# Opening of an eight-core encoder trunk: contiguous pieces of the first two weight units, and another order of the first roundings

### What does this kernel compute?

```python
def rms_norm(x, g):
    xf = x.astype(jnp.float32)
    y = xf * lax.rsqrt(jnp.mean(xf * xf, axis=-1, keepdims=True) + EPS)
    return (y * g.astype(jnp.float32)).astype(x.dtype)
...
def gmlp_mixer(hn, w_in, b_in, ln_g, ln_b, w_s, b_s, w_out):
    bsz, seq, _ = hn.shape
    z = jax.nn.gelu(hn @ w_in + b_in)
    u, v = jnp.split(z, 2, axis=-1)
    ...
    return gated @ w_out
...
def reference(x, ...):
    h = x
    for layer in range(DEPTH):
        ...
        hn = rms_norm(h, norm_mix_pre[layer])
        if layer < N_A_LAYERS:
            mix = gmlp_mixer(hn, ...)
        else:
            mix = swa_sink_mixer(hn, k_band, v_band, ...)
        h = h + rms_norm(mix, norm_mix_post[layer])
        ff = swiglu(rms_norm(h, norm_ffn_pre[layer]), f_w_gate_up[layer], f_w_down[layer])
        h = h + rms_norm(ff, norm_ffn_post[layer])
    return h
```

### What does the change do?

The first two units lie in memory piece by piece, and each piece (256 KB for unit 0, 512 KB for unit 1) is a transfer with a semaphore of its own; before, unit 0 came in two halves and unit 1 in one. ScalarE squares all own columns before it rounds x. TensorE runs 16 warming transposes instead of 20 ahead of the first slab, and takes the high passes of two quarters before the low pass of the first. VectorE scales the halo before it makes the low parts of x, and makes the low parts of the third and fourth quarters before those of x's second half. Unit 2 comes ahead of the bias.

```diff
--- before.py
+++ after.py
@@ -117,7 +117,7 @@
 
 
 WARM_START = 26
-WARM_ROWS = 20
+WARM_ROWS = 16
 BUSY_NORM = 11
 BUSY_PROBS = 11
 BUSY_SECOND = 2
@@ -312,7 +312,7 @@
     loaded = [sem(f"loaded{r}") for r in range(NR + NR_MORE + NR_FIRST)]
     w_hi, w_lo, unit_done = sem("w_hi"), sem("w_lo"), sem("unit_done")
 
-    first_loaded = sem("first_loaded")
+    first_loaded = [sem(f"first_loaded{e}") for e in range(len(EARLY))]
     piece_hi, piece_lo = sem("piece_hi"), sem("piece_lo")
     x_loaded = {t: sem(f"x_loaded_{t}") for t in tiles}
     b_loaded, b_rounded, b_split, b_zeroed, bias_first = [
@@ -443,10 +443,11 @@
                     sp.wait_ge(w_lo, split(before) + 1)
                 sp.dma_start(raw[r][:, :], weights[i]).then_inc(loaded[r], 16)
 
-            def load_first():
-                for e, landed in enumerate((first_loaded, loaded[0])):
-                    c = slice(e * UNIT // 2, (e + 1) * UNIT // 2)
-                    sp.dma_start(raw[0][:, c], weights[0, :, c]).then_inc(landed, 16)
+            def load_piece(u, p):
+                n = PIECES[u]
+                landed = loaded[u] if p == n - 1 else first_loaded[EARLY.index((u, p))]
+                rows_of = weights[u, p * P // n:(p + 1) * P // n, :].rearrange("r (a c) -> (r a) c", a=n)
+                sp.dma_start(raw[u][:, piece(u, p)], rows_of).then_inc(landed, 16)
 
             def load_spatial():
 
@@ -464,8 +465,10 @@
 
             sp.dma_start(h_own[:, :], x_own).then_inc(x_loaded["o"], 16)
             sp.dma_start(h_halo[:, :], x_halo).then_inc(x_loaded["h"], 16)
-            load_first()
-            for i in range(1, UNITS):
+            for u, n in PIECES.items():
+                for p in range(n):
+                    load_piece(u, p)
+            for i in range(len(PIECES), UNITS):
                 if i == NR + NR_FIRST:
                     load_spatial()
                 if i == NR + 4:
@@ -685,9 +688,8 @@
                         own_pass(XS, 0, WH, 0, [own[p]], BANK, first=0)
                         pe.wait_ge(x_lo, x_before(0, "o", 0) + p + 1)
                         own_pass(XS, 1, WH, 0, [own[p]], BANK)
-                        if p % 2 == 0:
-                            pe.wait_ge(*piece_of(0, p, w_lo, piece_lo))
-                            own_pass(XS, 0, WL, 0, [own[p]], BANK)
+                    pe.wait_ge(*piece_of(0, 2 * h, w_lo, piece_lo))
+                    own_pass(XS, 0, WL, 0, [own[2 * h]], BANK)
                     x_there(0, "h")
                     halo_pass(WH, 0, halo[2 * h:2 * h + 2], BANK, first=0)
                     pe.wait_ge(*piece_of(0, 2 * h + 1, w_lo, piece_lo))
@@ -1123,7 +1125,7 @@
                 nc.scalar.activation(halo, halo, ACT.Gelu_apprx_tanh, scale=h_rstd["h"][:, 0:1]).then_inc(act_halo, 1)
 
             def hi_piece(u, p):
-                act.wait_ge(first_loaded if (u, p) in ((0, 0), (0, 1)) else loaded[u], 16)
+                act.wait_ge(loaded[u] if p == PIECES[u] - 1 else first_loaded[EARLY.index((u, p))], 16)
                 c = piece(u, p)
                 nc.scalar.activation(WH[u][:, c], raw[u][:, c], ACT.Copy).then_inc(piece_of(u, p, w_hi, piece_hi)[0], 1)
 
@@ -1155,9 +1157,8 @@
             act.wait_ge(b_zeroed, 1)
             for q in range(B_PARTS):
                 act.dma_start(b_raw[32 * q:32 * q + B_SLABS, :], b_slabs).then_inc(b_loaded, 16)
-            square_h(0, "o", [0])
+            square_h(0, "o")
             xt_hi(0, "o", 0)
-            square_h(0, "o", [1])
             hi_piece(0, 0)
             hi_piece(0, 1)
             xt_hi(0, "h", 0)
@@ -1167,8 +1168,8 @@
             hi_piece(1, 0)
             hi_piece(1, 1)
             square_h(0, "h")
+            hi(2)
             round_bias()
-            hi(2)
             round_factors()
             slab_factors(0)
             slab_factors(1)
@@ -1477,18 +1478,18 @@
             nc.vector.memset(f(b_sum[:, :]), 0.0).then_inc(b_zeroed, 1)
             for h in range(2):
                 nc.vector.memset(f(b_scale[h][:, :]), 0.0).then_inc(s_zeroed, 1)
+            scale_xt_halo(0)
             xt_lo(0, "o", 0)
-            scale_xt_halo(0)
             lo_piece(0, 0)
             xt_lo(0, "h", 0)
             lo_piece(0, 1)
-            xt_lo(0, "o", 1)
             lo_piece(0, 2)
             lo_piece(0, 3)
+            xt_lo(0, "o", 1)
             lo_piece(1, 0)
             lo_piece(1, 1)
+            lo(2)
             split_bias()
-            lo(2)
             split_factors()
             for i in range(len(PIECES) + 1, NW):
                 lo(i)
@@ -1759,6 +1760,8 @@
         gate_up_units(gate_up[0]), ffn_down_units(down[0]), kv, in_units(w_q), down_units(w_o),
         gate_up_units(gate_up[1]), ffn_down_units(down[1])])
     assert weights.shape == (UNITS, P, UNIT)
+    for u, n in PIECES.items():
+        weights[u] = weights[u].reshape(P, n, UNIT // n).transpose(1, 0, 2).reshape(P, UNIT)
     mix_pre, mix_post = np.asarray(norm_mix_pre), np.asarray(norm_mix_post)
     ffn_pre, ffn_post = np.asarray(norm_ffn_pre), np.asarray(norm_ffn_post)
     gains = np.stack([mix_pre[0], ffn_pre[0], np.asarray(kv_norm), mix_pre[1], ffn_pre[1],
```

### What does the profiler show before the change?

The page is one execution under the profiler, slowest core; times in us unless marked ns, Lnnn a source line. Parts: engine busy times, 40 slices in busy tenths (PEclk is TensorE's granted clock), DMA queues, the critical chain, the costliest instruction groups (busy, mean ns, idle before and its releaser), DMA issues.

```text
span 447.0 us, 5380 instructions; the slowest of 8 cores (445.3 to 447.0 us)
## 1 busy us (share of the span) xinstructions
PE 436.5 (98%) x2054; PEld 350.6 (78%) x2054; DVE 339.7 (76%) x368; ACT 281.2 (63%) x339; POOL 31.2 (7%) x53
## 2 busy tenths in 40 slices
PE   8899999999999999999999999999999999999994
PEld 7688887777887787888888888877767788888883
DVE  2859689998646969666767645379887999999882
ACT  3788655554346787566565553385866987778751
POOL 3202020000010600000000000040000100000000
PEclk9999999999999999999999999999999999999998
DMA  8999979865642499866655656620899899999941
GB/s 198 340 345 335 327 267 266 298 224 191 207 180 94 158 290 301 287 235 229 241 188 196 239 226 244 225 95 0 248 309 350 308 309 329 348 338 345 345 160 47
DMA packets 16957, 110.19 MB, mean 247 GB/s; under 512 B 2506, under 2 KB 2506, under 8 KB 4388
## 3 DMA queue, kind: packets, MB, share of 16 engines
q1 hardware_dynamic: 16740, 109.78, 72.2%
q10 hardware_dynamic: 192, 0.07, 0.1%
HBM read 109.32 MB, written 0.52 MB: 246 GB/s over the span
## 4 chain that ended last, share of the span: by engine, by line
PE 85%; DVE 6%; DMA 4%; ACT 3%; issue 1%; POOL 0%; SPq 0%; DVEq 0%; POOLq 0%; ACTq 0%
PE ps L586 55%; PE ps L593 22%; DMA raw<-weights 4%; DVE WL L1333 2%; PE ps L740 2%; DVE XS L1350 1%; PE ps L742 1%; PE ps L718 1%; PE ps L755 1%; ACT WH L1035 1%; PE ps L887 1%; PE ps L752 1%; ACT prob L1287 1%; ACT XS L1087 1%; PE ps L955 0%
## 5 line engine op out<-in xcount | busy, mean ns | idle before, releaser
L1333 DVE TENSOR_TENSOR WL<-raw,WH 128x2048 fp32r<-128x2048 f32 x94 | 214.1, 2288 | 50.5 <-ACT WH L1035 49.7
L1035 ACT ACTIVATE WH<-raw 128x2048 fp32r<-128x2048 f32 x96 | 183.4, 1915 | 58.9 <-PE ps L586 53.0
L586 PE MATMUL ps<-WH,XS 128*128 128x512 f32 x480 | 121.1, 393 | 0.6 <-ACT WH L1128 0.5
L586 PEld LDWEIGHTS ps<-WH,XS 128*128 128x128 f32 x480 | 89.1, 188 | 19.9 <-ACT WH L1128 0.7
L586 PE MATMUL ps<-WL,XS 128*128 128x512 f32 x240 | 65.3, 391 | 1.1 <-DVE WL L1414 1.1
L586 PE MATMUL ps<-WH,HS 128*128 128x512 f32 x240 | 59.5, 390 | 0.0
L586 PEld LDWEIGHTS ps<-WL,XS 128*128 128x128 f32 x240 | 45.0, 188 | 11.6 <-DVE WL L1414 2.2
L586 PEld LDWEIGHTS ps<-WH,HS 128*128 128x128 f32 x240 | 44.9, 188 | 9.3
L593 PE MATMUL ps<-WH,XS 128*128 128x512 f32 x152 | 42.7, 400 | 0.1
L593 PE MATMUL ps<-WL,XS 128*128 128x512 f32 x152 | 41.4, 392 | 0.1
L593 PEld LDWEIGHTS ps<-WL,XS 128*128 128x128 f32 x152 | 28.3, 188 | 7.1 <-DVE WL L1333 1.4
(11 more groups left out here) (173 smaller groups left out, 423.3 us busy)
## 6 DMA issues: line engine op xcount, KB each, us to landing
raw<-weights SPq DMA_DIRECT2D x98, 1024.0 KB, 10.0
ln<-ln_gb SPq DMA_DIRECT2D x4, 512.0 KB, 15.6
g_post<-gains SPq DMA_DIRECT2D x4, 512.0 KB, 8.6
raw<-weights SPq DMA_DIRECT2D x2, 512.0 KB, 9.4
h_own<-x_own SPq DMA_DIRECT2D x1, 512.0 KB, 5.1
y<-xn_own SPq DMA_DIRECT2D x2, 256.0 KB, 2.1
h_halo<-x_halo SPq DMA_DIRECT2D x1, 256.0 KB, 6.9
ws<-ws_first SPq DMA_DIRECT2D x1, 256.0 KB, 20.8
```

The source lines that it names most:

```text
L586: mm = nc.tensor.matmul(dst, own_part(x, k, part), w[split(u) % NW][:, slot * width:(slot + 1) * width], start=k == first, stop=k == last)
L1035: nc.scalar.activation(WH[split(i) % NW][:, :], raw[r][:, :], ACT.Copy).then_inc(w_hi, 1)
L1333: nc.vector.tensor_tensor(WL[split(i) % NW][:, :], raw[RAW[i][0]][:, :], f(WH[split(i) % NW][:, :]), ALU.subtract).then_inc(w_lo, 1)
```

### How long did it take before?

| | |
|---|---|
| median of 3 runs | 448.82 us |
| the profiled execution's own time | 448.77 us |
| its span on the slowest core | 447.0 us (other cores from 445.3) |
| TensorE (PE) matmul | 436.5 us, 98% |
| VectorE (DVE) | 339.7 us, 76% |
| ScalarE (ACT) | 281.2 us, 63% |
| DMA | 110.19 MB, mean 247 GB/s |
| chain that ended last | PE 85%, DVE 6%, DMA 4%, ACT 3% |

### What was expected?

TensorE was taken to bound the kernel, busy for 98% of the span. An earlier start (1.0 us) and less waiting (1.3 us) summed to a 2.3 us gain; predicted 446.6 us, range 445.6 to 448.2 us.

### Faster or slower?

New time over old: 1.0403, so slower.

The changed kernel took 467.09 us (median of 7, 466.57 to 467.36) against 449.03 us (median of 7) before: ratio 1.0403, 95% interval 1.0386 to 1.042. It is 18 us slower.

What follows compares the result with a forecast made beforehand.

Steps and rivals of the forecast that it cites:

- The start: TensorE's first product in the opening: predicted about 1.0 us earlier, at 10.6 us instead of 11.59 us.
- the first quarter: First 256 KB of unit 0's weights: estimated to land by about 9.7 us, against 10.91 us for the earlier 512 KB.
- the 1.07 us stop: TensorE's stop before 16.46 us, laid to VectorE's order: the new order was to take out most of it.
- 1.0 us of waiting left in the first two units: Waiting allowed for the halo's low part near 12.6 us and the second low quarter behind it.
- the second unit's work ended: End of the second unit on TensorE: forecast near 20.8 us instead of 23.1 us.
- the forecast gain of 2.3 us: Total saving in the opening: 1.0 us from the start plus 1.3 us of less waiting.
- Nothing downstream would hold it: After the opening: nothing downstream in the first 30 us waits for a transfer; third unit split by 21.6 us, needed at 23.8 us.
- should therefore move every later matmul forward: Matmuls after the second unit: TensorE has no gap there, so time saved earlier, 2.3 us, was to carry through.
- The strongest way to end slower: First units' transfers: 2 KB rows move slower, both rounding engines run 1.5 us late, 450.3 us; slower by over 0.2%: 0.04.

### Why was the prediction wrong?

The main cause of the measured outcome is TensorE's granted clock. In each of the seven executions of the changed kernel one to four pairs of cores fall from a clock of 1.00 to 0.81 early on (in the profiled one at 18.1 us, coming back at 177.2 us), where a matmul of 128x512 takes 0.2625 us instead of 0.23 us; that is 20 us of loss on these cores in the 159 us, against some 2 us that the change saves, and the slowest core sets the time: 467.09 us. What set it off is VectorE's new order, shown by undoing it alone: with the low parts of x's second half back ahead of those of the third and fourth quarters, the changed kernel took 447.5 us, while with 20 transposes put back instead it stayed at 467.5 us on the same chip. Whether the order needs the rest of the change beside it was not tested. That it works through the stop it takes out of TensorE's opening is supported but not settled. A short wait put into TensorE's list alone, with VectorE's new order kept, gave 447.45 us, with every core's clock up in five of six executions, but on a second chip; with VectorE's old order and extra matmuls in part of the stop, one execution of six fell again (467.33 us). On a third chip, which lowered the clock of every kernel, all eight cores fell at 18 to 20 us in spite of the short wait. And in the changed kernel's profiled execution four cores without a stop kept their clock, so the stop's absence alone does not decide it.

Point by point:

- The start would gain 1.0 us, from 11.59 to 10.6 us, with the first quarter there by 9.7 us. Right on the start, which came at 10.37 us, a gain of 1.2 us; but the quarter came over a microsecond sooner than forecast (it was being rounded at 8.58 us), and it was the end of the 16 transposes that let the first product begin. The kernel before with the contiguous transfers alone is 0.3% faster (448.15 us).
- VectorE's order would take out most of the 1.07 us stop, with 1.0 us of waiting left in the first two units. Right in kind, with less left than forecast: the 40 matmuls took 9.6 us for the 9.2 us of a full stream, so 0.4 us of waiting, and the second unit's work ended near 20.0 us, forecast 20.8 us. (Less the forecast gain of 2.3 us, 448.8 us come to 446.5 us; the forecast says 446.6.)
- Nothing downstream would hold it. Nearly so: three of the six cores that kept their clock had one new wait of 0.41 or 0.42 us near 31 us, for VectorE to read out the halo of the first slab. Cores that kept their clock took 443.4 to 445.6 us against 445.3 to 447.0 us, 2 us for the 2.3 us forecast. That agrees with the changed kernel with VectorE's old order put back, 1.8 us faster than before.
- Time saved ahead of the second unit "should therefore move every later matmul forward". This is the step that failed. It took the 0.23 us of a matmul as given. The windows of the kernel before that it rested on show a clock of 1.00, and nothing was asked about what keeps it there; the sum held no term for the engine's pace, and the range (445.6 to 448.2 us) no case in which it changes. In its place, the later matmuls of the lowered cores took 0.2625 us each for 159 us, and moved back by 20 us instead of forward by 2.
- The strongest way to end slower was put on small rows of 2 KB and late rounding, 450.3 us. The transfers were not slower: from 6 to 9 us the eight cores moved 262 to 293 GB/s, where in the kernel before six had 151 to 182 and two 295 and 299. The true way to end slower, a lower granted clock, was not among the rivals.

The Trainium skill, TensorE: Matmul & The Clock Gate, section Seeing it yourself, describes a peak-current limit that takes TensorE to 13/16 of its clock (81.2%) once three cores of a die run dense matmuls, and holds it there while the load lasts. The level agrees with the 0.81 of these traces. The reach does not: there the whole die falls, here pairs of cores do, with the other pair of the die at 1.00; the clock came back at 177.2 us with the matmuls going on; and the profiled kernel before runs dense matmuls on all eight cores for 447 us at a mean clock of 0.996 or more. Only the third chip of the experiments lowered all eight cores whatever the kernel, and there in spells. Here the measurement decides.

### What carries over to other kernels?

With all eight cores at dense matmuls, look at the granted clock of each core, in every execution, before believing a gain in TensorE's stops: here an order on VectorE that took the last stop of about a microsecond out of TensorE's opening set off 20 us of loss. If the clock falls soon after a stop was removed, put parts of the change back one at a time and keep the one that leaves the clock up; here all of the change but one order on VectorE gives 447.5 us, 0.4% faster than before. Repeat on more than one chip, since one of the three chips of the experiments lowered the clock of every kernel, and a stop that went with a kept clock on another did not keep it there.

### What did the runs show of the hardware?

The lowered clock comes in pairs of neighbouring cores, and stays for a like time: 159 us in the changed kernel's core 2 (18.1 to 177.2 us), and with 20 transposes 161 us on core 0 (17.2 to 178.3 us) and 160 us on core 6 (18.8 to 178.9 us). On the third chip it came in many spells: in the changed kernel's profile there the first began at 17 to 18 us on every core, most were of 15 us on cores 0 to 3 and of 4 to 18 us on cores 4 to 7, and one near the end was of some 70 us. At 0.81 a matmul of 128x512 took 14% longer, 0.2625 us for 0.23 us, while the clock's ratio alone would be 1 / 0.81, 23%.

The opposite also shows. In the kernel before with 16 transposes, core 0 had a stop of 1.91 us behind its first products; the row behind it, and windows of TensorE (busy time, clock, DMA share, GB/s):

```profile
15.39 0.53 PE L586 MATMUL ps<-WL,XS 128*128 128x512 f32 x1 [1.91 <-DVE WL L1414]
...
13.00:14.00 1.00, 0.48 (x3) 1.00 1.02 279
14.00:15.00 1.00, 0.00 (x0) 1.00 1.20 393
15.00:16.00 1.00, 0.61 (x2) 0.87 0.84 295
16.00:17.00 1.00, 1.00 (x4) 0.50 1.00 311
...
19.00:20.00 1.00, 1.00 (x5) 0.92 1.08 311
```

TensorE is busy for 0.48 us, not at all, and for 0.61 us in the three windows from 13 to 16 us; then the clock is at 0.50, the level of 1.2 GHz, until it rises after 19 us, and this core became the slowest (447.7 us). So in the openings profiled outside the third chip, every core with a stop of 0.24 to 1.5 us kept its clock, no stop at all went with 20 us of loss on some cores and with none on others, and one of 1.9 us was followed by the low level for a while. On the third chip 0.24 us did not keep it.
